# First attention layer of a two-block network: the order of its preparatory steps on four engines, and the PSUM bank of one projection

**Profiler page.** The page is one execution under the profiler, slowest core; times in us unless marked ns, Lnnn a source line. Parts: engine busy times, 40 slices in busy tenths (PEclk is TensorE's granted clock), DMA queues, the critical chain, the costliest instruction groups (busy, mean ns, idle before and its releaser), DMA issues.

```text
span 1309.5 us, 19367 instructions
## 1 busy us (share of the span) xinstructions
PE 1267.2 (97%) x7906; PEld 1128.8 (86%) x7906; DVE 901.0 (69%) x1151; ACT 697.3 (53%) x893; POOL 142.7 (11%) x168
## 2 busy tenths in 40 slices
PE   8999999998799999999999999999999999899997
PEld 7888888888688888889878888889999989788886
DVE  6876655566766666567877666688898876766666
ACT  5445555555655555544844444438876763444441
POOL 0000000005604000010000000000325342000000
PEclk9999999999899999999999999989999999999999
DMA  8675666645058766666147555544544325455551
GB/s 279 193 233 163 206 193 194 193 161 170 24 145 209 212 190 189 187 188 209 34 161 246 189 190 188 184 144 146 156 135 150 127 89 183 161 197 191 192 192 65
DMA packets 214888, 224.52 MB, mean 171 GB/s; under 512 B 7312, under 2 KB 192016, under 8 KB 214672
## 3 DMA queue, kind: packets, MB, share of 16 engines
q1 hardware_dynamic: 211472, 213.41, 51.2%
q10 hardware_dynamic: 2304, 7.77, 1.7%
q0 software_dynamic: 1024, 2.10, 1.0%
HBM read 222.20 MB, written 1.05 MB: 170 GB/s over the span
## 4 chain that ended last, share of the span: by engine, by line
PE 81%; DVE 10%; ACT 4%; issue 2%; POOL 2%; DMA 1%; DVEq 0%; SPq 0%; ACTq 0%
PE ps L508 20%; PE ps L732 18%; PE ps L499 12%; PE ps L519 7%; PE ps L529 5%; DVE wlo L1607 3%; PE ps L693 2%; PE ps L1030 2%; ACT whi L1145 2%; PE ps L480 2%; PE ps L482 2%; PE ps L481 2%; PE ps L491 2%; DVE ssm_taps L2046 1%; PE ps L598 1%
## 5 line engine op out<-in xcount | busy, mean ns | idle before, releaser
L1607 DVE TENSOR_TENSOR wlo<-raw,whi 128x2048 fp32r<-128x2048 f32 x202 | 463.0, 2300 | 143.7 <-ACT whi L1145 143.0
L1145 ACT ACTIVATE whi<-raw 128x2048 fp32r<-128x2048 f32 x202 | 384.4, 1908 | 56.6 <-PE ps L732 29.3
L508 PE MATMUL ps<-act,whi 128*128 128x512 f32 x1264 | 300.4, 390 | 0.0
L508 PEld LDWEIGHTS ps<-act,whi 128*128 128x128 f32 x1264 | 235.0, 188 | 47.2
L499 PEld LDWEIGHTS ps<-act,wlo 128*128 128x128 f32 x1416 | 181.0, 191 | 7.1 <-DVE wlo L1607 1.0
L499 PE MATMUL ps<-act,wlo 128*128 128x256 f32 x1416 | 183.9, 283 | 0.6 <-DVE wlo L1607 0.6
L1192 ACT ACTIVATE low_sb<-ps 128x512 f32<-128x512 f32 x88 | 52.4, 595 | 185.7 <-PE ps L499 185.7
L519 PE MATMUL ps<-whi,act 128*128 128x256 f32 x736 | 139.2, 289 | 4.0 <-DVE k_lo L1812 3.0
L519 PEld LDWEIGHTS ps<-whi,act 128*128 128x128 f32 x736 | 117.9, 196 | 5.7 <-DVE k_lo L1812 3.2
L732 PE MATMUL ps<-whi,hidhi 128*128 128x512 f32 x368 | 114.1, 391 | 0.0
L732 PE MATMUL ps<-wlo,hidhi 128*128 128x512 f32 x368 | 113.6, 390 | 0.0
(11 more groups left out here) (234 smaller groups left out, 1751.2 us busy)
## 6 DMA issues: line engine op xcount, KB each, us to landing
raw<-in_mlp_w SPq DMA_DIRECT2D x128, 512.0 KB, 4.4
raw<-in_ffn_w_gate_up SPq DMA_DIRECT2D x88, 512.0 KB, 5.2
raw<-in_ssm_w_in SPq DMA_DIRECT2D x50, 512.0 KB, 4.7
raw<-in_ffn_w_down SPq DMA_DIRECT2D x44, 512.0 KB, 5.1
raw<-in_conv_w_in SPq DMA_DIRECT2D x24, 512.0 KB, 4.7
raw<-in_attn_w_in SPq DMA_DIRECT2D x18, 512.0 KB, 4.9
raw<-in_ssm_w_out SPq DMA_DIRECT2D x16, 512.0 KB, 4.0
raw<-in_attn_w_qkv SPq DMA_DIRECT2D x12, 512.0 KB, 4.5
```

The lines of the kernel that those rows point to most:

```text
L508: e.matmul(bank2(b + f), hi[:, k, f * P:(f + 1) * P], act[:, :, k, :], start=k == 0, stop=False, skip_group_check=True)
L1145: e.activation(whi[s][:, :], raw[s][:, :], ACT.Copy).then_inc(*rounded.up(c))
L1607: e.tensor_tensor(wlo[s][:, :], raw[s][:, :], f32(whi[s][:, :]), ALU.subtract).then_inc(*split.up(c))
```

**Starting point.**

- median of the timed runs: 1312.19 us
- the profiled execution's own time: 1311.29 us
- its span in the profile: 1309.5 us
- TensorE busy: 1267.2 us, 97%
- VectorE busy: 901.0 us, 69%
- ScalarE busy: 697.3 us, 53%
- GpSimd busy: 142.7 us, 11%
- granted TensorE clock, mean: 0.991 of full speed
- chain that ended last, TensorE's share: 81%

**Task.**

```python
def swa_sink_attention(h, w_qkv, q_gain, k_gain, sinks, w_o):
    ...
    qkv = h @ w_qkv
    ...
    q = rmsnorm(q, q_gain)      # per head of 64
    k = rmsnorm(k, k_gain)
    ...
    scores = jnp.einsum('bnqkgd,bnskd->bnkgqs', qb, kw).astype(jnp.float32) * scale
    ...
    alibi = -slopes[:, :, None, None] * dist.astype(jnp.float32)[None, None]
    scores = scores + alibi[None, None]
    scores = jnp.where(mask[None, :, None, None], scores, -jnp.inf)
    ...
    logits = jnp.concatenate([scores, sink_col], axis=-1)
    p = jax.nn.softmax(logits, axis=-1)[..., :-1]
    out = jnp.einsum('bnkgqs,bnskd->bnqkgd', p.astype(vw.dtype), vw)
    return out.reshape(bsz, s, N_Q_HEADS * HEAD_DIM) @ w_o

def first_block(x, ...):
    for i in range(DEPTH):
        h = rmsnorm(x, norm_mixer[i])
        ...                     # i = 0: short convolution; i = 1: swa_sink_attention
        x = x + mix
        h = rmsnorm(x, norm_ffn[i])
        x = x + swiglu_ffn(h, ffn_w_gate_up[i], ffn_w_down[i])
    return x
```

**Patch.** On GpSimd the biases of group 0 are made as soon as the layer's input has been scaled, those of group 1 behind the first rate, and the other four rates follow without biases between them. The values' chunk 5 goes to bank 6 in place of bank 5 and TensorE no longer waits for the low part of the second keys ahead of it; the third queries are transposed into bank 5, behind the second scores. VectorE makes the low parts of the second keys and queries ahead of the fourth chunk's scaling and of the split of chunk 6, and the first bias step ahead of the last sum of squares; the second bias step and the scaling of the last queries change places. ScalarE rounds chunk 6 behind the second queries' high parts, calls one exponential on a constant column (which places its table load there), and makes the first group's exponentials ahead of the third queries' high parts.

```diff
+        exp_seen = scratch(1)
...
-        QKV_BANKS = {"swa": tuple((SWA + n) % SLOTS for n in range(5)) + (5,),
+        QKV_BANKS = {"swa": tuple((SWA + n) % SLOTS for n in range(5)) + (6,),
...
                     if n == 0:
                         e.wait_ge(*copied(st, {"swa": 5, "na": 7}[st]))
-                        if st == "swa":
-                            e.wait_ge(*qk_lo(st, "q2"))
...
# TensorE
-                           5: [heads("q2", 6, 4 * P, [head_normed(3), qk_lo("swa", "q0")]), lambda: score("swa", 1)]}
+                           5: [lambda: score("swa", 1), heads("q2", 5, 4 * P, [head_normed(3), qk_lo("swa", "k1")])]}
                 for n in range(2, 6):
                     if n == 5:
                         score("swa", 0)
-                        e.wait_ge(*qk_lo("swa", "k1"))
                     token_chunk(SWA + n, QKV_BANKS["swa"][n], between.get(n, ()))
...
# ScalarE
                 copy(3)
-                hi(c0 + 6)
                 turn_heads("swa", "k1", 5, k_t, 2, "k_gain")
                 turn_heads("swa", "q1", 7, q_t, 2, "q_gain")
+                hi(c0 + 6)
                 copy(4)
-                turn_heads("swa", "q2", 6, q_t, 4, "q_gain")
+                e.wait_ge(*halved())
+                e.activation(exp_seen, minus_half[:, 0:1], ACT.Exp)
                 exps(0)
+                turn_heads("swa", "q2", 5, q_t, 4, "q_gain")
                 copy(5)
                 exps(1)
...
# VectorE
                 head_sum(3)
-                lo(c0 + 6)
-                head_norm(3)
                 turn_heads("swa", "k1", 5, k_t, 2, "k_gain")
                 turn_heads("swa", "q1", 7, q_t, 2, "q_gain")
+                head_norm(3)
+                lo(c0 + 6)
+                weigh(0)
                 head_sum(4)
-                weigh(0)
+                turn_heads("swa", "q2", 5, q_t, 4, "q_gain")
+                weigh(1)
                 head_norm(4)
-                turn_heads("swa", "q2", 6, q_t, 4, "q_gain")
-                weigh(1)
                 normalise(0)
                 turn_heads("swa", "q3", 7, q_t, 6, "q_gain")
...
# GpSimd
-            for n in range(2):
-                head_rate(n)
             e.wait_ge(const_landed[TABLE_IN], 16)
+            e.wait_ge(*scaled(2, 1, 1))
             make_bias(0)
-            head_rate(2)
+            head_rate(0)
             make_bias(1)
-            for n in (3, 4):
+            for n in range(1, 5):
                 head_rate(n)
             for n in range(2, N_GROUPS):
                 make_bias(n)
```

**Estimate beforehand.** TensorE was taken to bound the attention layer up to the values' chunk, VectorE and ScalarE's softmax after; of 3.0 + 0.5 + 1.7 = 5.2 us, 4.0 lasts: 1312.2 - 4.0 = 1308.2 us. Predicted 1308.3 us, range 1306.8 to 1310.2.

**After the run.** The kernel needs nearly the same time, 0.41% less.

The changed kernel takes 1306.33 us, the median of 6 runs (1304.49 to 1307.84), beside 1312.11 us (6 runs, 1310.71 to 1312.59) before: a ratio of 0.9959, 95% interval 0.9949 to 0.9969. By the medians it is 5.8 us less, by the ratio 5.4 us. Measured again it takes 1307.70 us (6 runs, 1304.74 to 1309.05) beside 1311.34 us (10 runs): 0.9965, 0.9952 to 0.9978, by the medians 3.6 us less, by the ratio 4.6 us.

What follows compares the result with a forecast made beforehand.

Steps and rivals of the forecast that it cites:

- The sum for TensorE: Attention layer up to the end of chunk 5: TensorE gains 3.0 + 0.5 + 1.7 = 5.2 us.
- a wait for the second keys' low part: TensorE ahead of the values' chunk: 3.0 us, from VectorE's order, removed by the new bank.
- a wait for a scaling: TensorE ahead of the values' chunk: 0.5 us for the second queries' scaling, mostly removed by the early biases.
- lower clock behind the wait: Values' products: clock at 0.91 then 0.75 over two 5 us stretches costs about 1.7 us; full clock without idle time.
- What is given back: Ahead of the first transposes of probabilities: 1.2 us of TensorE's gain becomes a wait, leaving 4.0 us.
- the forecast's way to be slower: Attention: longer wait lowers the clock, split and held-up GpSimd delay first groups over 4.0 us; about 1314 us; slower 0.03.
- the new PSUM bank: At the values' chunk: the new bank removes TensorE's 3.0 us wait.
- the rest of the kernel was taken to last as long in every run: Behind the first probabilities: groups run as before, lead kept to the next layer, so 1312.2 - 4.0 = 1308.2 us.

**Why the prediction was right in direction and layer, and wrong in its range.**

The forecast was 1308.3 us with a range of 1306.8 to 1310.2; the first median is 1306.33 us, 0.5 us below the range, and the second, 1307.70 us, inside it.

**The main cause of the gain.** The changed layer ends 4.1 us earlier: its last sum starts at 372.79 us where it started at 376.88 us. In a second trace of the same kernel the lead is 3.8 us. With two idle stretches of TensorE in a later, unchanged layer filled by extra products in both kernels, so that the clock stays full there, the times are 1309.27 and 1305.37 us, 3.9 us apart. The layer ends earlier mostly because TensorE no longer stands idle for 3.0 us ahead of the values' chunk, for a low part of the keys that VectorE made late: either of two ways of ending that wait, tried alone, gives 3.1 or 3.4 of the 3.9 us.

**The sum for TensorE held.** The forecast was 3.0 us of a wait for the second keys' low part, 0.5 us of a wait for a scaling, and 1.7 us of lower clock behind the wait. Both waits are gone from the list, and the values' products run at a granted clock of 1.00 where they had 0.91 and 0.75. TensorE reaches the first transposes of probabilities, its wait for them left out, at 332.72 us where it reached them at 337.77 us: 5.05 us earlier, against the 5.2 us of the forecast.

**What is given back held.** The forecast laid the old durations in the new orders and put the first transposes of probabilities at 334.2 us, with 1.2 us of the gain turned into a wait of TensorE. They stand at 334.44 us, and the wait grew from 0.41 to 1.72 us, 1.3 us. The groups behind keep their pace, VectorE busy 9.69 of 10 us against 9.70. The clock did fall behind the longer wait, as the forecast's way to be slower had it: to 0.62 and 0.70 from 335 to 345 us, where the kernel before had 1.00 and 0.78, and 0.54 in the next 5 us. It did not cost the gain, as VectorE paces that stage: the lead is 3.7 us at the first probabilities and 4.1 us at the layer's end.

**Which edit ends the 3.0 us: named wrongly.** The forecast gave it to the new PSUM bank. With the old bank, the old wait and TensorE's old order put back in the changed kernel there is no wait ahead of the values' chunk, the probabilities come at 334.48 us, and the time is 1305.86 us, 0.5 us from 1305.37 us. Both times are of kernels with the extra products. In the changed kernel VectorE makes the low part at 322.00 us, ahead of the 2.28 us split, where it stood at 327.20 us. The bank with TensorE's new order, alone in the kernel before, gives 3.1 us (1309.27 to 1306.18 us). Each is enough for most of the wait, so counting the bank as its only cause was wrong, though the sum was not touched by it. Of the orders of VectorE, ScalarE and GpSimd none was tried by itself.

**GpSimd: the wait went, by little.** Group 0's biases took 6.29 us beside two splits and take 2.31 us ahead of them. But group 1's now run beside a split and take 4.51 us where they took 2.36 us, and the multiply for the second queries' rate, too, meets a split and takes 2.17 us where it took 0.20 us. So the second queries' scaling comes only 0.31 us earlier (319.72 to 319.41 us). That was enough to end the 0.5 us wait, which stayed where TensorE's part alone was changed; GpSimd's part was not tried alone.

**The step that failed: the rest of the kernel was taken to last as long in every run.** The forecast subtracted the layer's 4.0 us from the median of three runs and drew a range of 3.4 us. The granted clock in layers that the change does not touch falls or does not fall from run to run. One run of the changed kernel took 1304.49 us, another 1309.05 us: 4.6 us apart, more than the whole range. Summed over stretches of 5 us, falls behind the layer took 2.3 us of full-speed time from the first and 6.8 us from the second. In the first the stretches at 865 and 870 us had clocks of 0.66 and 1.00 and that at 1050 us 1.00; in the second they had 0.50, 0.85 and 0.74, and 1120 us had 0.66. The profiled run of the kernel before, at 0.84 and 0.50 from 865 to 875 us and 0.66 at 1055 us, lost more there than the first, and 2.8 of the 6.9 us between those two traces arise there: the lead of the changed kernel is 4.1 us on entering the state-space layer and 6.9 us on leaving it.

The Trainium skill, "TensorE: Matmul & The Clock Gate", Part 1, says of the slow start that it is "run-variable", since the phase of the activity monitor differs when a kernel starts. In the middle of this kernel, too, the falls differ from run to run, as the two traces of the changed kernel show.

**How much of the 5.8 us was luck.** The two measurements of the whole gain, 5.8 and 3.6 us, have overlapping intervals, and the layer's 4 us lies between. The mean granted clock of each run is known for all twelve runs of the changed kernel (0.993 on average in the first six, 0.992 in the second) and for 25 runs of the kernel before, measured beside the later kernels (0.991). Runs of like clock differ by less than the first medians: at 0.991 the means are 1311.2 us before (11 runs) and 1308.1 us after (3 runs), at 0.994 they are 1309.3 us (4) and 1305.5 us (2), so 3.1 and 3.8 us. The first six runs of the changed kernel had the higher clock, and part of their 5.8 us is luck.

**What stays open.** The clocks of the runs of the kernel before that stood beside those first six are not known, and no run shows why the clock falls in one run and not in the next.

**What to carry to other kernels.**

When an engine waits for a result that another engine makes late, lay the old durations in the new orders engine by engine up to the next common wait: that gave the first probabilities to 0.2 us here, while the vanished waits and the clock, summed for TensorE alone, would have said 5.2 us. Ask for each wait whether two edits each remove it, and credit neither alone without a run. And take the scatter of the clock in the unchanged stages into the range before reading a difference of a few tenths of a per cent, or compare the start of one instruction right behind the changed stage.

**What the runs showed of the hardware.**

In these traces a fall of the clock cost what the engine that sets the pace lost. Where that is TensorE, the stretch of 0.66 at 1120 us loses 0.34 x 5 = 1.7 us of full-speed time, and the kernel before with those extra products lost 1.5 us of its lead there: 32 products took 5.55 us, and 4.07 us at full clock in the changed kernel with them. Both stood behind the same idle stretch of 2.57 us. In the softmax, which VectorE paces, the two traces of the changed kernel have these stretches, first the slower run:

```profile
335.00:340.00 5.00, 2.58 (x21) 2.15 (x20) 3.37 (x19) 2.86 (x11) 2.81 (x4) 0.56 0.00 0
340.00:345.00 5.00, 5.00 (x34) 3.79 (x34) 4.03 (x21) 3.19 (x13) 4.73 (x7) 0.50 0.02 5
345.00:350.00 5.00, 3.79 (x42) 2.65 (x38) 4.76 (x19) 4.54 (x18) 4.76 (x6) 0.92 0.00 0
```

It lost 2.2 + 2.5 + 0.4 = 5.1 us of full-speed time against 1.9 + 1.5 = 3.4 us (0.62 and 0.70 from 335 to 345 us) in the other, yet ended the layer only 0.3 us later (373.07 and 372.79 us).

In the kernel before, the clock fell behind idle stretches of 2.19 us (to 0.50 from 870 to 875 us) and 2.02 us (to 0.66 from 1055 to 1060 us) in the state-space layer. Filling both with products kept the clock at 1.00 there in all four kernels that had them, but not elsewhere: in three of the four a fall came between 1115 and 1125 us (0.66, 0.66, and 0.75 with 0.91), where the kernel before had none.

GpSimd stood still beside a split. In the changed kernel a multiply of 128x8 numbers that takes 0.20 us where no split runs took 2.17 us when it began 0.17 us behind the start of a split of 2.28 us on VectorE:

```profile
315.32 2.28 DVE L1607 TENSOR_TENSOR wlo<-raw,whi 128x2048 fp32r<-128x2048 f32 x1
...
315.49 2.17 POOL L2215 TENSOR_SCALAR small<-small 128x8 f32<-128x8 f32 x1 [3.68 <-DVE small L1872]
...
322.17 0.20 POOL L2215 TENSOR_SCALAR small<-small 128x8 f32<-128x8 f32 x1 [2.79 <-DVE small L1872]
```

The Trainium skill, "SBUF — State Buffer", "SBUF: two separate sides", calls the port pair that the two engines share "an exclusive lock, not a bandwidth split"; these rows agree, as the split ends at 317.60 us and the multiply at 317.66 us.
